# Front weights in halves, gate banks waited for one by one, and the last norm shared by ScalarE and VectorE

## The chip, the cores and the metric

The kernel runs on one core of one Trainium2 chip. The metric is the device time of one execution in microseconds (us). Times inside the kernel are read from a profile of one execution and count from the start of its span.

Engines: PE is TensorE (matrix products), ACT is ScalarE, DVE is VectorE, POOL is GpSimd, SP is the engine that issues nearly all transfers (DMAs). A name with q at its end (SPq, PEq) is that engine's instruction queue, and PEld is the loading of TensorE's stationary operand.

## The reference

One decoder block on 256 tokens of width 1024, in float32:

```python
mod = silu(c) @ w_ada + b_ada                     # six rows of 1024: shift, scale, gate, twice
h = rmsnorm(x, g_pre_mix) * (1 + sc1) + sh1
z = h @ w_in                                      # 1024 x 5632: q, k, v | pool input | two gates
q, k = partial_rope(q, k)
a = softmax(q0 k0) - lam * softmax(q1 k1)         # differential attention, 8 heads, causal
o = rmsnorm(a @ v, g_subln) * (1 - lam_init)
y_a, y_b = o @ w_proj_a, multiscale_pool(u) @ w_proj_b
x = x + gt1 * rmsnorm((sigmoid(ga) * y_a + sigmoid(gb) * y_b) @ w_out, g_post_mix)
h = rmsnorm(x, g_pre_ffn) * (1 + sc2) + sh2
f = moe(h)                                        # top 4 of 32 experts, 1024 -> 2 x 1024 -> 1024
x = x + gt2 * rmsnorm(f, g_post_ffn)              # the last norm
```

## The kernel before

The tokens are two tiles (`tt`) of 128. Every engine has its own program, written out in order; semaphores tie them together, and the order of the code is the order on the engine.

**Front.** The dense weights come as 26 chunks (`CHUNKS`) of eight k-tiles by 512 columns (2048 KB), one transfer each, into a ring of three slots. SP issues them in order (`load`), each after the chunk that used its slot has been consumed (`wait_used`). The first four are columns of `w_ada` (`mod(0)` to `mod(3)` below): PE waits for a chunk (`wait_chunk`), multiplies it with silu(c) in 16 passes (`modulation`, L625), ACT copies the row to SBUF, PE turns it into columns (`to_columns`, L635), and DVE makes shift and scale of them (L1403). The 16 passes put eight k-tiles on four quarters of the array's columns, so they run in two turns of four k-tiles. DVE then modulates the normed and turned x into `hT` (L1410).

**Input projection.** For precision each product with `w_in` is split: ACT rounds a quarter of a chunk (two k-tiles) into `p_hi` (`rounded_quarter`, L1087), DVE makes the rest `p_lo` (`split_rest`, L1421), and PE runs three products of hi and lo parts (`split_quarter`, L648 to L650), into one PSUM bank for each tile. `p_hi` and `p_lo` are rings of three quarters. `hT` is split in the same way into `hT_hi` (ACT) and `hT_lo` (DVE). Chunks 0 to 6 of `w_in` are used ahead of the attention, with six later chunks of `w_ada` between them.

**Attention.** 16 units of one head and one tile run in a pipeline. In pass i PE does `scores(i)`, one quarter of the last four `w_in` chunks (`late_quarter(i)`, the gates, into banks 6 and 7), `turn_probs(i-1)` and `values(i-2)`. After four quarters ACT takes tanh of the two gate banks (`gates_out`, L1165), one instruction for each; PE's next `late_quarter` writes the same banks, so in passes 4, 8 and 12 it waited for both:

```python
                if i % QUARTERS == 0 and i:
                    pe.wait_ge(gates_copied, NT * i // QUARTERS)
```

On ACT `gates_out` stands ahead of the pass's other work and behind the copies of `values(i-3)` (`o_sq`, `o`).

**Experts.** Work comes in 37 items of up to 64 tokens of one expert. An expert's weights are 12 units of 1024 KB in a ring of one expert; a unit is loaded when PE has used the one before it in its place (`unit_done`, L509 on SP, L900 on PE). A chunk of `w_ada` for the last gate is computed inside the last item.

**Last norm.** PE's last `scatter` (L933) leaves the sum of the experts in four PSUM banks, two for each tile. ACT squares a tile of 1024 columns with a running sum (L1332), then DVE multiplies it with the gate row (L1846), then DVE computes the inverse root of both tiles in 13 small steps (`inverse_rms`: an integer guess and three Newton steps), then multiplies and adds x (L1850), tile by tile; SP stores each tile with one transfer of 512 KB (L592).

## Time and profile before

| | |
|---|---|
| time before, median of 3 runs | 1358.49 us (1357.9 to 1358.81) |
| time of the profiled execution | 1356.42 us |
| its span in the trace | 1353.9 us |
| busy share of the span | PE 91%, PEld 40%, DVE 27%, ACT 19%, POOL 2% |
| moved by DMA | 470.42 MB, mean 347 GB/s |
| mean granted clock of TensorE | 0.988 of full speed |

The span runs from the first to the last instruction; the time has some 2.5 us more around it. A busy share is a mean over stages with different limits: here a front that waits for weights, a dense stage up to about 300 us, an expert stage, and a tail of a few us. In the rows of the trace "[1.99 <-DMA x]" behind an instruction is how long its engine had been idle just before it and what ended that.

### The profile page before, as it was taken

How to read it: one execution, taken by the hardware profiler on the slowest of the kernel's cores; microseconds unless marked ns; L12 is line 12 of the kernel's file. 1: busy time of each engine (PE TensorE's matmuls, PEld its weight loads, DVE VectorE, ACT ScalarE, POOL GpSimd, SP SyncE). 2: the span in 40 equal slices, each digit the busy share in tenths (PEclk: the TensorE clock that was granted, in tenths of full speed). 3: DMA queues.
4: the chain of work that ended last, by engine and by line, in shares of the span. 5: the costliest groups of instructions: out<-in, count | busy, mean ns of one | idle time of the engine just before them, and what ended most of it. 6: DMA issues, size and time to landing. Idle time of an engine off the chain costs nothing.

```text
span 1353.9 us, 20521 instructions
## 1 busy us (share of the span) xinstructions
PE 1235.1 (91%) x7543; PEld 537.6 (40%) x7544; DVE 359.5 (27%) x884; ACT 263.5 (19%) x623; POOL 27.1 (2%) x24
## 2 busy tenths in 40 slices
PE   4899999979999999988889998888899988889995
PEld 1677676643343334323223332232333322323431
DVE  2553777372211121111111121111121111111113
ACT  1444564241111111111111111111111111111111
POOL 0007000000000000000000000000000000000000
PEclk9899999979999999999999999999999999999998
DMA  8988635653999799999997999999799999997994
GB/s 329 349 320 295 218 125 188 247 162 125 396 409 410 284 395 410 409 410 409 410 410 292 410 409 410 409 410 409 317 382 410 410 410 410 410 410 288 410 409 173
DMA packets 138017, 470.42 MB, mean 347 GB/s; under 512 B 9021, under 2 KB 9610, under 8 KB 137866
## 3 DMA queue, kind: packets, MB, share of 16 engines
q1 hardware_dynamic: 137610, 468.93, 89.3%
q10 hardware_dynamic: 384, 1.18, 0.2%
q8 instruction: 14, 0.23, 0.1%
q14 instruction: 9, 0.07, 0.0%
HBM read 469.04 MB, written 1.05 MB: 347 GB/s over the span
## 4 chain that ended last, share of the span: by engine, by line
PE 48%; SPq 27%; DMA 20%; issue 3%; DVE 1%; ACT 1%; DVEq 0%; ACTq 0%
SPq L509 25%; PE ps L900 25%; DMA ring<-in_w_exp_dram 17%; PE pss L648 3%; PE pss L650 2%; PE pss L649 2%; PE pss L830 2%; PE ps L892 2%; PE pss L933 1%; PE ps L648 1%; PE pss L615 1%; DMA ring<-in_w_ada_dram 1%; PE ps L650 1%; PE ps L625 1%; PE ps L649 1%
## 5 line engine op out<-in xcount | busy, mean ns | idle before, releaser
L900 PE MATMUL ps<-ring,xe 128*64 128x512 f32 x2368 | 547.6, 599 | 43.7 <-DMA ring<-in_w_exp_dram 40.9
L900 PEld LDWEIGHTS ps<-ring,xe 128*64 128x64 f32 x2368 | 159.0, 136 | 360.3 <-issue 233.0
L900 PE MATMUL ps<-ring,aT 128*64 128x512 f32 x1184 | 274.0, 598 | 24.9 <-DMA ring<-in_w_exp_dram 24.5
L1805 DVE TENSOR_SCALAR zg<-ps 128x256 f32<-128x256 f32 x74 | 31.4, 425 | 487.6 <-PE ps L900 487.6
L900 PEld LDWEIGHTS ps<-ring,aT 128*64 128x64 f32 x1184 | 80.0, 136 | 185.5 <-issue 144.9
L1291 ACT ACTIVATE sg<-zg 128x256 f32<-128x256 f32 x74 | 30.9, 417 | 442.2 <-DVE zg L1805 442.2
L1833 DVE SCALAR_TENSOR_TENSOR ye_lo<-ps,wslot,ye_hi 128x512 fp32r<-128x512 f32 x37 | 27.8, 751 | 318.7 <-ACT ye_hi L1320 318.7
L1087 ACT ACTIVATE aT<-ps 128x256 f32<-128x256 f32 x74 | 28.4, 384 | 283.1 <-PE ps L924 283.1
L1421 DVE TENSOR_TENSOR p_lo<-ring,p_hi 128x1024 fp32r<-128x1024 f32 x52 | 65.2, 1259 | 57.5 <-ACT p_hi L1087 57.5
L648 PE MATMUL pss<-p_hi,hT_hi 128*128 128x512 f32 x144 | 59.2, 411 | 5.4 <-DVE p_lo L1421 5.4
L1087 ACT ACTIVATE p_hi<-ring 128x1024 fp32r<-128x1024 f32 x52 | 54.6, 1060 | 45.5 <-PE pss L650 30.8
L892 PE MATMUL ps<-onehot,hp 128*128 128x64 bf16 x1776 | 59.0, 194 | 1.1 <-DVE onehot L1695 1.1
L892 PEld LDWEIGHTS ps<-onehot,hp 128*128 128x128 bf16 x1776 | 57.9, 99 | 1.6 <-DVE onehot L1695 1.2
L649 PE MATMUL pss<-p_lo,hT_hi 128*128 128x512 f32 x144 | 56.8, 394 | 0.0
L650 PE MATMUL pss<-p_hi,hT_lo 128*128 128x512 f32 x144 | 56.7, 394 | 0.0
L1320 ACT ACTIVATE ye_hi<-ps,wslot 128x512 fp32r<-128x512 f32 x37 | 25.4, 687 | 111.7 <-PE ps L900 111.7
L924 PEld LDWEIGHTS ps<-consts,act_t 128*128 128x128 f32 x148 | 14.9, 141 | 60.0 <-issue 60.0
L1810 DVE TENSOR_TENSOR zg<-zg,sg 128x256 f32<-128x256 f32 x74 | 31.5, 425 | 11.2 <-ACT sg L1291 8.2
L933 PE MATMUL pss<-ye_hi,selT 64*128 64x512 f32 x148 | 33.0, 442 | 1.6 <-DVE ye_lo L1833 1.6
L648 PEld LDWEIGHTS pss<-p_hi,hT_hi 128*128 128x128 f32 x144 | 27.4, 190 | 14.7 <-issue 6.8
L924 PE MATMUL ps<-consts,act_t 128*128 128x128 f32 x148 | 32.4, 301 | 0.0
L1812 DVE SCALAR_TENSOR_TENSOR act_t<-zu,zg 128x256 f32<-128x256 f32 x74 | 31.4, 425 | 2.5
(277 smaller groups left out, 867.4 us busy)
## 6 DMA issues: line engine op xcount, KB each, us to landing
ring<-in_w_exp_dram SPq DMA_DIRECT2D x384, 1024.0 KB, 18.2
ring<-in_w_in_dram SPq DMA_DIRECT2D x11, 2048.0 KB, 10.8
ring<-in_w_ada_dram SPq DMA_DIRECT2D x10, 2048.0 KB, 8.6
ring<-in_w_proj_a_dram SPq DMA_DIRECT2D x2, 2048.0 KB, 8.4
ring<-in_w_out_dram SPq DMA_DIRECT2D x2, 2048.0 KB, 7.6
gate_w<-in_w_ada_dram SPq DMA_DIRECT2D x2, 2048.0 KB, 10.7
ring<-in_w_proj_b_dram SPq DMA_DIRECT2D x1, 2048.0 KB, 7.5
x<-in_x_dram SPq DMA_DIRECT2D x2, 512.0 KB, 9.8
```

Of the source, the lines that this page charges most:

```text
L509: sp.dma_start(unit(j), src.rearrange("a (k p) n -> p (a k) n", p=P)).then_inc(unit_loaded[j], 16)
L648: nc.tensor.matmul(dst(tt), hi[:, k, rows_of], w_h, start=(k == 0), stop=False)
L649: nc.tensor.matmul(dst(tt), hi[:, k, rows_of], w_l, start=False, stop=False)
L650: last = nc.tensor.matmul(dst(tt), lo[:, k, rows_of], w_h, start=False, stop=(k == KD - 1))
L892: last = nc.tensor.matmul(bank(b)[:, k * SLOTS:(k + 1) * SLOTS], hp[:, part, tt, k * P:(k + 1) * P], onehot[:, tt, 0:SLOTS], start=(part = ...
L900: last = nc.tensor.matmul(bank(b)[tile * SLOTS:(tile + 1) * SLOTS, :], lhs, rhs[:, cols + tile * COLS:cols + (tile + 1) * COLS], start=sta ...
L924: last = nc.tensor.transpose(bank(7)[:, at:at + P], act_t[:, part, b * P:(b + 1) * P], ident)
L933: last = nc.tensor.matmul(bank(tt * 2 + half)[:, :], selT[own, tt * P:(tt + 1) * P], part[own, :], start=False, stop=last_one and part is ...
L1087: return nc.scalar.activation(dst, src, ACT.Copy)
L1421: nc.vector.tensor_tensor(p_lo[q % Q_RING], ring[:, slot_of(n), own], p_hi[q % Q_RING].bitcast(F32), ALU.subtract).then_inc(quarter_split, 1)
L1805: nc.vector.tensor_scalar(zg[:, :], z[:, 0:COLS:2], LIMIT, None, ALU.min).then_inc(gate_ready, 1)
L1810: nc.vector.tensor_tensor(zg[:, :], zg[:, :], sg[:, :], ALU.mult).then_inc(g_act_ready, 1)
```

## The change

Three places change, with no effect on each other's data.

1. Each of the 26 front chunks comes in two transfers, k-tiles 0 to 3 and 4 to 7, each with a semaphore of its own. `modulation` takes the k-tiles of the first half in its first turn, and waits for the second half only ahead of its second turn. `rounded_quarter` waits for the half that holds its quarter.
2. In passes 4, 8 and 12 of the attention `late_quarter` waits for bank 6 ahead of its first six products and for bank 7 ahead of the other six, and `values(i-2)` stands ahead of it instead of behind `turn_probs(i-1)`.
3. The last norm works on halves of 512 columns, each one PSUM bank: while ACT squares one bank of a tile, DVE multiplies the other one with the gate row, and then they change places. ACT loads the table with the root ahead of its squares, and takes the root of the mean; DVE makes one Newton step of it. The output is stored in four transfers of 256 KB.

```diff
-        slot_loaded = [sem(f"slot{s}_loaded") for s in range(NSLOT)]
+        slot_loaded = [[sem(f"slot{s}_half{h}_loaded") for h in range(2)] for s in range(NSLOT)]
...
                 dst = ring[:, slot_of(n), :].rearrange("p (k n) -> p k n", k=shape)
-                sp.dma_start(dst, source(kind, b)).then_inc(slot_loaded[slot_of(n)], 16)
+                src = source(kind, b)
+                for h in range(2):
+                    ks = slice(h * shape // 2, (h + 1) * shape // 2)
+                    sp.dma_start(dst[:, ks, :], src[:, ks, :]).then_inc(slot_loaded[slot_of(n)][h], 16)
...
-            for tt in range(NT):
-                sp.wait_ge(y_ready, tt + 1)
-                sp.dma_start(out[0, tt * P:(tt + 1) * P, :], y_sb[:, tt, :]).then_inc(stored, 16)
-            sp.wait_ge(stored, 16 * NT)
+            for i in range(2 * NT):
+                tt, half = i // 2, i % 2
+                own = slice(half * COLS, (half + 1) * COLS)
+                sp.wait_ge(y_ready, i + 1)
+                sp.dma_start(out[0, tt * P:(tt + 1) * P, own], y_sb[:, tt, own]).then_inc(stored, 16)
+            sp.wait_ge(stored, 16 * 2 * NT)
...
                 for turn_ in range(KD // TILES):
+                    if n is not None:
+                        wait_chunk(n, (turn_,))
                     for tile in range(TILES):
-                        k = tile * (KD // TILES) + turn_
+                        k = turn_ * TILES + tile
...
                 for tt in range(NT):
+                    if freed is not None:
+                        pe.wait_ge(gates_copied, freed + tt + 1)
...
             def late_quarter(i):
-                if i % QUARTERS == 0 and i:
-                    pe.wait_ge(gates_copied, NT * i // QUARTERS)
-                split_quarter(LATE_QUARTER + i, hT_hi, hT_lo, lambda tt: bank(6 + tt))
+                split_quarter(LATE_QUARTER + i, hT_hi, hT_lo, lambda tt: bank(6 + tt),
+                              NT * (i // QUARTERS - 1) if i % QUARTERS == 0 and i else None)
...
+                chunk_ends = 0 < i < UNITS and i % QUARTERS == 0
+                if chunk_ends:
+                    values(i - 2)
                 if i < UNITS:
                     late_quarter(i)
...
-                if i >= 2:
+                if i >= 2 and not chunk_ends:
                     values(i - 2)
...
-                if q % QUARTERS == 0:
-                    act.wait_ge(slot_loaded[slot_of(n)], 16 * loads_up_to(n))
+                if q % 2 == 0:
+                    act.wait_ge(slot_loaded[slot_of(n)][q % QUARTERS // 2], 16 * loads_up_to(n))
...
+            nc.scalar.activation(sq_root[:, :], ident[:, 0:1], ACT.Sqrt)
             for tt in range(NT):
-                act.wait_ge(tile_summed, tt + 1)
-                nc.scalar.activation(y_squares[:, tt, :], ps_s[tt][:, :, :].rearrange("p a b -> p (a b)"), ACT.Square,
-                                     accum_out=st[:, 6 + tt:7 + tt]).then_inc(y_squared, 1)
+                for i, half in enumerate((0, 1)):
+                    act.wait_ge(tile_summed, tt + 1)
+                    if i:
+                        act.wait_ge(y_gained, 2 * tt + 1)
+                    nc.scalar.activation(y_squares[:, tt, half * COLS:(half + 1) * COLS], bank(2 * tt + half)[:, :],
+                                         ACT.Square, accum_out=y_ss[:, tt, half:half + 1]).then_inc(y_squared, 1)
+            act.wait_ge(y_mean, 1)
+            nc.scalar.activation(y_root[:, :], y_ss[:, :, 0], ACT.Sqrt).then_inc(y_rooted, 1)
...
             for tt in range(NT):
-                dve.wait_ge(y_squared, tt + 1)
-                step(nc.vector.tensor_tensor(y_sb[:, tt, :], ps_s[tt][:, :, :].rearrange("p a b -> p (a b)"),
-                                             gt[:, 1, :], ALU.mult))
-            inverse_rms(st[:, 6:6 + NT], D, EPS)
+                for i, half in enumerate((1, 0)):
+                    own = slice(half * COLS, (half + 1) * COLS)
+                    dve.wait_ge(tile_summed, tt + 1)
+                    if i:
+                        dve.wait_ge(y_squared, 2 * tt + 1)
+                    nc.vector.tensor_tensor(y_sb[:, tt, own], bank(2 * tt + half)[:, :], gt[:, 1, own], ALU.mult
+                                            ).then_inc(y_gained, 1)
+            v_, r_, t_ = (root[:, k, 0:NT] for k in range(3))
+            dve.wait_ge(y_squared, 2 * NT)
+            step(nc.vector.tensor_tensor(v_, y_ss[:, :, 0], y_ss[:, :, 1], ALU.add))
+            nc.vector.tensor_scalar(y_ss[:, :, 0], v_, 1.0 / D, EPS, ALU.mult, ALU.add).then_inc(y_mean, 1)
+            dve.wait_ge(y_mean, 1)
+            dve.wait_ge(y_rooted, 1)
+            step(nc.vector.reciprocal(r_, y_root[:, :]))
+            step(nc.vector.scalar_tensor_tensor(t_, r_, -0.5, r_, ALU.mult, ALU.mult))
+            step(nc.vector.tensor_tensor(t_, t_, y_ss[:, :, 0], ALU.mult))
+            step(nc.vector.scalar_tensor_tensor(r_, t_, 1.5, r_, ALU.add, ALU.mult))
+            dve.wait_ge(y_gained, 2 * NT)
             for tt in range(NT):
-                nc.vector.scalar_tensor_tensor(y_sb[:, tt, :], y_sb[:, tt, :], st[:, 6 + tt:7 + tt], x[:, tt, :],
-                                               ALU.mult, ALU.add).then_inc(y_ready, 1)
+                for half in range(2):
+                    own = slice(half * COLS, (half + 1) * COLS)
+                    nc.vector.scalar_tensor_tensor(y_sb[:, tt, own], y_sb[:, tt, own], r_[:, tt:tt + 1], x[:, tt, own],
+                                                   ALU.mult, ALU.add).then_inc(y_ready, 1)
```

Order of instructions, as the two programs have it. The names are those of tiles and semaphores in the code.

PE at the start, before: the first two chunks of `w_ada` (slots 1 and 2 of the ring), each with one wait.

```order
L625 MATMUL pss<-ring,silu_rep 32x512 [waits slot1_loaded,silu_ready]
L625 MATMUL pss<-ring,silu_rep 32x512 x7
L625 MATMUL pss<-ring,silu_rep 32x512 [waits slot2_loaded]
L625 MATMUL pss<-ring,silu_rep 32x512 x7
L609 MATMUL ps<-consts,qk 128x128 [waits xn_ready]
```

PE at the same place, of the change.

```order
L638 MATMUL pss<-ring,silu_rep 32x512 [waits slot1_half0_loaded,silu_ready]
L638 MATMUL pss<-ring,silu_rep 32x512 x3
L638 MATMUL pss<-ring,silu_rep 32x512 [waits slot1_half1_loaded]
L638 MATMUL pss<-ring,silu_rep 32x512 x3
L638 MATMUL pss<-ring,silu_rep 32x512 [waits slot2_half0_loaded]
L638 MATMUL pss<-ring,silu_rep 32x512 x3
L638 MATMUL pss<-ring,silu_rep 32x512 [waits slot2_half1_loaded]
L638 MATMUL pss<-ring,silu_rep 32x512 x3
L620 MATMUL ps<-consts,qk 128x128 [waits xn_ready]
```

Half of a chunk's instructions now stand ahead of the wait for its second half; none is added (an instruction here is one of the trace's two passes).

PE in pass 4 of the attention, before, from the end of pass 3: scores (L726), then the gate product (L648 to L650).

```order
L615 MATMUL ps<-v,attT 128x128 [waits o_copied,attT_ready]
L615 MATMUL ps<-v,attT 128x128
L726 MATMUL pss<-qkT 128x128 [waits scores_copied]
L726 MATMUL pss<-qkT 128x128
L648 MATMUL ps<-p_hi,hT_hi 128x512 [waits quarter_split,gates_copied]
L649 MATMUL ps<-p_lo,hT_hi 128x512
L650 MATMUL ps<-p_hi,hT_lo 128x512
```

PE at the same place, of the change (L626 is values, L739 scores, L663 to L665 the gate product).

```order
L626 MATMUL ps<-v,attT 128x128 [waits o_copied,attT_ready]
L626 MATMUL ps<-v,attT 128x128
L739 MATMUL pss<-qkT 128x128 [waits scores_copied]
L739 MATMUL pss<-qkT 128x128
L626 MATMUL ps<-v,attT 128x128 [waits o_copied,attT_ready]
L663 MATMUL ps<-p_hi,hT_hi 128x512 [waits gates_copied,quarter_split]
L664 MATMUL ps<-p_lo,hT_hi 128x512
L665 MATMUL ps<-p_hi,hT_lo 128x512
L663 MATMUL ps<-p_hi,hT_hi 128x512
L664 MATMUL ps<-p_lo,hT_hi 128x512
L665 MATMUL ps<-p_hi,hT_lo 128x512
L663 MATMUL ps<-p_hi,hT_hi 128x512 [waits gates_copied]
```

The value product of the unit before last stands ahead of the gate product, and the gate product has a second wait after six of its twelve instructions.

ACT at the end of the program, of the change, from the last instruction of the last item on; before, only the two squares of 128x1024 stood behind `ye_hi`.

```order
L1335 ACTIVATE ye_hi<-ps,wslot 128x512 [waits unit_done]
L1345 ACT_TABLE_LOAD
L1345 ACTIVATE sq_root<-consts 128x1
L1351 ACTIVATE ring,y_ss<-pss 128x512 [waits tile_summed]
L1351 ACTIVATE ring,y_ss<-pss 128x512 [waits y_gained,tile_summed]
L1351 ACTIVATE ring,y_ss<-pss 128x512 [waits tile_summed]
L1351 ACTIVATE ring,y_ss<-pss 128x512 [waits y_gained,tile_summed]
L1354 ACTIVATE y_root<-y_ss 128x2 [waits y_mean]
```

A table load, a root of one column, four half squares and a root of two columns stand where two whole squares stood; every second square waits for DVE's product out of the same bank.

## Rows read from the trace of the kernel before

**Rows 1.** The page's part on the chain that ended last, shares by engine

```profile
PE 48%; SPq 27%; DMA 20%; issue 3%; DVE 1%; ACT 1%; DVEq 0%; ACTq 0%
```

**Rows 2.** Waits of SP's queue, 320 to 1320 us: total, times, longest

```profile
SPq L509 <- PE ps L900: 219.4, 98, 18.8
```

**Rows 3.** Waits of PE, 320 to 1320 us: total, times, longest

```profile
PE ps L900 <- DMA ring<-in_w_exp_dram: 65.4, 106, 0.7
```

**Rows 4.** Timeline of the front: start us, us, engine, line, operation

```profile
20.69 3.34 PE L625 MATMUL pss<-ring,silu_rep 128*32 128x512 f32 x16 [5.33 <-DMA ring<-in_w_ada_dram]
...
31.54 1.92 PE L625 MATMUL pss<-ring,silu_rep 128*32 128x512 f32 x16 [1.99 <-DMA ring<-in_w_ada_dram]
...
36.81 0.63 ACT L1087 ACTIVATE hT_hi<-hT 128x512 fp32r<-128x512 f32 x1 [2.69 <-DVE hT L1410]
...
38.33 1.06 ACT L1087 ACTIVATE p_hi<-ring 128x1024 fp32r<-128x1024 f32 x1 [0.88 <-DMA ring<-in_w_in_dram]
...
39.41 1.23 DVE L1421 TENSOR_TENSOR p_lo<-ring,p_hi 128x1024 fp32r<-128x1024 f32 x1 [1.13 <-ACT p_hi L1087]
...
40.78 0.76 PE L648 MATMUL pss<-p_hi,hT_hi 128*128 128x512 f32 x1 [5.45 <-DVE p_lo L1421]
```

**Rows 5.** Front by stretches: stretch, length, PE, PEld, DVE, ACT, POOL busy, PEclk, DMA, GB/s

```profile
36.00:39.00 3.00, 0.00 (x0) 0.00 (x0) 2.28 (x5) 1.30 (x2) 0.00 (x0) 0.71 1.05 387
...
42.00:45.00 3.00, 3.00 (x10) 2.33 (x10) 3.00 (x6) 1.79 (x3) 0.00 (x0) 0.65 0.50 179
```

**Rows 6.** Timeline of ACT, fourth chunk of w_in

```profile
72.35 2.01 ACT L1087 ACTIVATE p_hi<-ring 128x1024 fp32r<-128x1024 f32 x2 [4.15 <-DMA ring<-in_w_in_dram]
```

**Rows 7.** Chain around 77 us, first product with that chunk: start us, us

```profile
77.11 0.43 PE pss L648
```

**Rows 8.** Waits of PE, 40 to 330 us: total, times, longest

```profile
PE ps L648 <- ACT gates L1165: 3.5, 3, 1.2
```

**Rows 9.** Timeline around pass 4 of the attention

```profile
160.65 0.27 ACT L1087 ACTIVATE qk<-ps 128x128 f32<-128x128 f32 x1
160.80 1.09 ACT L1165 ACTIVATE gates<-ps 128x512 f32<-128x512 f32 x2
...
161.94 0.50 PE L648 MATMUL ps<-p_hi,hT_hi 128*128 128x512 f32 x1 [1.18 <-ACT gates L1165]
...
165.00 0.39 PE L615 MATMUL ps<-v,attT 128*128 128x128 f32 x2
...
165.32 0.70 PE L726 MATMUL pss<-qkT 64*128 64x256 f32 x4
```

**Rows 10.** Timeline of the tail

```profile
1341.85 1.02 ACT L1332 ACTIVATE ring<-pss 128x1024 f32<-128x1024 f32 x1 [1.61 <-PE pss L933]
...
1343.07 2.48 DVE L1846 TENSOR_TENSOR ring<-pss,gt 128x1024 f32<-128x1024 f32 x2 [2.04 <-ACT ring L1332]
...
1348.17 2.48 DVE L1850 SCALAR_TENSOR_TENSOR ring<-ring,st,x 128x1024 f32<-128x1024 f32 x2
1349.48 1.55 SPq L592 DMA_DIRECT2D out_dram<-ring  x2
```

**Rows 11.** Chain near 285 us, a square of 512 columns and reading its sum

```profile
285.46 0.70 ACT gates L1216 x2
```

**Rows 12.** Timeline of DVE, 290 to 293 us, mean ahead of a root to next product

```profile
290.61 0.15 DVE L1658 TENSOR_SCALAR root<-st 128x1 f32<-128x1 f32 x1
...
291.88 1.41 DVE L1618 SCALAR_TENSOR_TENSOR qk<-qk,st,hT 128x512 f32<-128x512 f32 x2
```

**Rows 13.** Timeline of ACT, table load in front of an exponential

```profile
295.81 1.28 ACT L1249 ACT_TABLE_LOAD   x1
297.11 0.53 ACT L1249 ACTIVATE ex<-logit,negtop 128x32 f32<-128x32 f32 x2
```

**Rows 14.** The two stores of the output (L592)

```profile
DMA to landing us min/median/max: 2.7/2.7/2.8
```

**Rows 15.** Transfers of expert weights, 320 to 1320 us, in 40 slices

```profile
GB/s 112 411 410 410 409 264 367 409 410 410 410 409 410 410 410 381 278 409 410 409 410 410 409 409 410 410 247 410 409 410 409 410 409 410 409 410 243 412 410 409
```

More of the change, by code:

```diff
@@ L193, in block_kernel @@
         st = sb("st", [P, 16])
+        y_ss = sb("y_ss", [P, NT, 2])
+        y_root = sb("y_root", [P, NT])
         silu_rep = sb("silu_rep", [P, KD, P // TILES])
@@ L465, in block_kernel @@
         stored = sem("stored")
+        y_gained = sem("y_gained")
+        y_mean = sem("y_mean")
+        y_rooted = sem("y_rooted")
         gate_loaded = sem("gate_loaded")
@@ L599, in chunk, with wait_chunk @@
                 return ring[:, slot_of(n), :].rearrange("p (k n) -> p k n", k=k)
-            def wait_chunk(n):
-                pe.wait_ge(slot_loaded[slot_of(n)], 16 * loads_up_to(n))
+            def wait_chunk(n, halves_of=(0, 1)):
+                for h in halves_of:
+                    pe.wait_ge(slot_loaded[slot_of(n)][h], 16 * loads_up_to(n))
             def turn(src, done, group, b):
@@ L637, in to_columns, with split_quarter @@
                 return last
-            def split_quarter(q, hi, lo, dst):
+            def split_quarter(q, hi, lo, dst, freed=None):
                 quarter = q % QUARTERS
@@ L663, in _ @@
             for n in range(len(ADA_COLS)):
-                wait_chunk(n)
                 modulation(n, n).then_inc(mod_done, 1)
@@ L675, in later @@
                 n = CHUNKS.index(("ada", ADA_LATER[f]))
-                wait_chunk(n)
                 if f >= 2:
```

## The prediction

> **What bounds the kernel now.** I read the chain that ended last first. By engine it gives PE 48%, SP's queue 27% and DMA 20% [rows 1]; ACT and DVE together have 2%, so a wait on them is worth something only where the chain passes through them. Then I read who waits for whom in the expert stage, which is nearly three quarters of the span: SP's queue waits for PE's use of a unit (219.4 us in all) [rows 2], and PE waits for units (65.4 us, at most 0.7 us at a time) [rows 3]. Both are waits of one upon the other. Nothing in that stage hangs on a fixed time: if the dense stage ends earlier, transfers and products both begin earlier by as much. The same holds for SP's issues before it, which wait for PE or DVE. So a microsecond saved ahead of 300 us on PE's chain should be a microsecond at the end, and the tail counts in full.
>
> Three stretches of that chain are touched. In the front PE waits for chunk 3 until 31.54, ACT waits 0.88 us for the first chunk of w_in until 38.33, and PE starts its dense work at 40.78, after 5.45 us of idling [rows 4]. From 40 to 330 us PE waits for no transfer; among its waits are three for the tanh of the gates, 3.5 us in all [rows 8]. The tail is DVE's: products, 13 small steps, two last products, stores [rows 10].
>
> **Front, part by part.** The queue is full there (DMA share 1.05, 387 GB/s) [rows 5], so a chunk's second half lands when the whole chunk landed, and its first half earlier by the time of 1 MiB: 1.049 MB at 387 GB/s is 2.7 us. For chunk 3 this means that 8 of its 16 passes are done before 31.54, and the other 8 take 1.92 / 2 = 0.96 us. Shift, scale and hT come 0.96 us earlier: `hT_hi` runs on ACT from 35.85 to 36.48 instead of from 36.81 (0.63 us) [rows 4]. ACT's next instruction is the first `p_hi`; its half landed at 38.3 - 2.7 = 35.6, so it waits for nothing and starts at 36.50 instead of 38.33, 1.83 us earlier. DVE's `p_lo` follows: it waited 1.13 us for `p_hi` [rows 4], and since DVE's own work moves by 0.96 us and `p_hi` by 1.83, 1.13 - 0.87 = 0.26 us of that wait is left, so `p_hi` still sets it. PE starts at 38.95. **Gain 1.83 us.** Bounds: nothing, if the halves land together; and 1.6 us more, if TensorE's clock stayed up through the shorter pause. It fell from 2.4 to 1.2 GHz in the pause (a mean of 0.71 of full speed in 36 to 39 us) and is back within 42 to 45 us, where a mean of 0.65 makes 2.1 us of half speed [rows 5]; from 40.78 to 44.1 that is 3.3 us of products at half pace, 1.65 us lost. The pause shrinks only from 5.4 to about 4.5 us, so I take no gain there.
>
> What is late next? The chunks behind share the full queue, which does not get faster. The one that comes last for its use is the fourth of w_in: ACT waits for it until 72.35, and its `p_lo` is done at about 74.7 (`p_hi` 1.06, `p_lo` 1.23, hand-overs) [rows 4, 6]; PE uses it at 77.11 [rows 7]. PE now wants it at 75.28, so 0.5 us would be left even of a whole chunk, and its first half comes 2.7 us earlier. The second half's quarters are not wanted until two quarters later. SP's 26 extra issues cost nothing on the chain: they stand ahead of a full queue, and x, which they push back by one issue, is followed by work with slack.
>
> **Attention.** In pass 4 the scores end at 161.94 - 1.18 = 160.76. ACT copies o until 160.92 and takes both tanh from 160.80 in 1.09 us; PE starts 0.05 us after the second one [rows 9]. With a wait for each bank the gate product may start after the first tanh, at about 160.80 + 0.6 + 0.05 = 161.45, which gains 0.5 us; its first six products, half of the twelve that fill nearly all of 161.94 to 165.00, take some 1.4 us, so bank 7 is free long before they end. The value product now stands in the gap: it needs o copied (160.92), and its two passes, 0.32 us from start to the next instruction's start [rows 9], end at about 161.3, ahead of the first tanh. It is no longer paid for behind `turn_probs`, which gains 0.3 us. Queued behind the moved product are the gate product, which would have waited anyway, and `turn_probs(3)`, whose input DVE has ready by then. So 0.8 us in each of passes 4, 8 and 12: **gain 2.4 us**. Bounds: 0.9 us (the value product alone) and 3.5 us (the whole wait).
>
> **Tail.** ACT is free 1.61 us ahead of the first square at 1341.85 [rows 10]. Into this gap goes the table load, 1.28 us [rows 13], and a root of one column, about 0.2 us: 1341.75, so it is just covered; with 0.1 us of cover, any longer switch is paid in full. Then four rounds in which ACT squares one bank and DVE multiplies the other. A square of 512 columns with its sum takes 0.70 us [rows 11], a DVE operation of 512 columns 1.41 / 2 = 0.70 us [rows 12]: 4 x 0.70 = 2.8, to 1344.65. The sum of the halves costs one small step. Such steps take (1348.17 - 1345.55) / 13 = 0.20 us [rows 10], so the mean starts at 1344.87. From a mean's start over ACT's root and one Newton step to the next product it took 291.88 - 290.61 = 1.27 us [rows 12]; that puts the last products at 1346.14 instead of 1348.17, 2.03 us earlier. Four halves take 2 x 1.41 = 2.82 us against 2.48 [rows 10, 12], so the last one ends at 1348.96 instead of 1350.65. That is 1.7 us. The last store is half as large: its 262 KB less take 0.65 us at 401 to 410 GB/s [rows 15], out of 2.7 us from issue to landing [rows 14]. **Gain 2.35 us**; bounds 1.7 (the smaller store lands no sooner) and 2.7 (the halves overlap as the whole ones do).
>
> On the table load the row and a rule part. The row shows 1.28 us and the exponential 0.02 us behind it [rows 13]. The Trainium skill, "ScalarE: Activation LUTs", section "What ACT_TABLE_LOAD costs", puts a switch at about 2.66 us, 1.28 of load and 1.38 of drain. By that figure the first square would start about 1.05 us later and the sum below would be 5.55 us. The row goes into the sum.
>
> **The sum.** 1.83 + 2.4 + 2.35 = 6.6 us. Against the profiled execution this is 1356.42 to 1349.8, or 1353.9 to 1347.3 of span. The profiled execution lies 2.07 us under the median of the timed runs; a difference carries over, so the forecast is 1358.49 - 6.6 = **1351.9 us**. What a measurement of this kernel can tell from no change is about 0.2%, 2.7 us.
>
> **The rivals.**
>
> The front gains nothing (18%). Either the halves of a chunk land together, or the split modulations leave PE such pauses that they run at the lower clock. Chunk 1 ran so: 3.34 us for 16 passes against 1.92 us for chunk 3 [rows 4]; 8 passes at that pace take 1.67, 0.71 us more, and the column products behind them, some 1 us, would double. That eats the 0.96 us, and `p_hi` with it. Against it: the queue takes transfers in order, and PE's pause ahead of chunk 3, 1.99 us before the change without loss of pace [rows 4], becomes shorter. The time would be 1358.49 - 4.75 = 1353.7.
>
> ACT's hand-over in the tail is longer (6%): a drain beside the load, or roots and sums that cross more slowly than in rows 12. For it speaks that only 0.1 us of cover is left. A delay of 1.05 us in front of the first square gives 1352.95.
>
> The front slows down (5%). Each transfer may cost the queue a fixed time that the next does not hide. An upper bound from rows is what a store takes beyond moving its bytes: 2.7 - 1.3 = 1.4 us [rows 14, 15]. Chunk 3's second half then lands 4 x 1.4 later; the fourth chunk of w_in, eight extra transfers behind, would miss its use. With p us for each transfer the whole change comes to -6.6 + 4p, and from p = 0.8, where that chunk's 3.2 us of margin are gone, to about -9.8 + 8p: even at p = 1.23, slower by 1.4 us (1359.9) at p = 1.4, by over 0.2% from p = 1.57. Against it: expert weights come in transfers of just this size, and hold 409 to 411 GB/s in slice after slice [rows 15], more than the front's 387; a cost of 0.1 us would show as 4%. The Trainium skill, "DMA: Bandwidth & Descriptors", section "Anatomy of one DMA", fits 2.0 us and the bytes for each transfer that GpSimd issues; if all of the 2.0 us were paid here, the time would be about 1364.7. Rows 15 show that transfers in a queue hide it.
>
> The clock stays up in the front (6%): 1350.3.
>
> **How the numbers follow.** The forecast as worked out has 62%, the rivals 18, 6, 5 and 6%, and 3% is left for what I have not thought of. The forecast's own range is 1350.8 to 1353.0. The whole range takes in the clock at the low end, and the front without gain with the attention's low bound half taken at the high end: 1349.6 to 1354.8. All cases but the slow front and part of the rest are faster by more than 2.7 us: 0.91 faster, 0.05 within 0.2%, 0.04 slower.
>
> **What would show it.** Front: no idle time of ACT for w_in ahead of the first `p_hi`, PE's first split product at about 38.95, chunk 3's passes in two groups with a pause between. Attention: PE's three waits for the gates down from 1.18 us to about 0.2 each, with a wait of 0.2 for the copy of o ahead of the value product. Tail: the last products from about 4.3 us after the first square, against 6.3. Expert stage: as long as before, from PE's first L900 to its last L933. The prediction is wrong if that stage takes the gain back, if the first p_hi waits as before, or if the table load ends after the first square could start.

## The result and the profile after

The changed kernel takes 1347.32 us (median of 7 runs, 1345.48 to 1352.19); the kernel before, run beside it, 1357.18 (7 runs, 1354.05 to 1358.81). The ratio is 0.9938, 95% interval 0.9923 to 0.9953: **8.4 us faster**, where 6.6 were forecast. The time lies under the range (1349.6 to 1354.8). The forecast was 1351.9, so the time came 4.6 us lower. Of these, 1.3 are the base: the forecast was counted from 1358.49, the median of three runs, and more runs of the same kernel put it 1.3 us lower. Another 1.8 are gain beyond the 6.6, by the ratio. The other 1.5 are between the ratio and the two medians, which lie 9.9 us apart; they are inside the interval of 6.4 to 10.4 us.

The profiled span is 1345.5 us, against 1353.9. This table says where the 8.4 us between the two profiled executions lie; every row is a difference of start times in the two timelines.

| stretch | before, us | after, us | difference | forecast |
|---|---|---|---|---|
| start to first split product | 40.78 | 40.50 | -0.28 | -1.83 |
| to the late product's first quarter | 104.64 | 105.41 | +0.77 | 0 |
| attention, to the first item (passes 4, 8, 12) | 157.46 | 155.56 | -1.90 | -2.4 |
| first item to the keys' product | 3.98 | 2.06 | -1.92 | 0 |
| keys to the last scatter | 1034.22 | 1031.19 | -3.03 | 0 |
| last scatter to the end | 12.82 | 10.78 | -2.04 | -2.35 |

So everything ahead of the first item and the tail together gave 3.5 us in this pair, and the two stretches in which nothing was edited gave 5. The chain of the changed kernel, in the page's part on it, has the shares of [rows 1] with some of the queue's wait gone over to PE:

```profile
PE 52%; SPq 25%; DMA 19%; issue 2%; DVE 1%; ACT 1%; DVEq 0%; ACTq 0%
```

**Front.** The timeline of the changed kernel; it answers to [rows 4].

```profile
19.55 1.93 PE L638 MATMUL pss<-ring,silu_rep 128*32 128x512 f32 x8 [5.22 <-DMA ring<-in_w_ada_dram]
22.25 1.93 PE L638 MATMUL pss<-ring,silu_rep 128*32 128x512 f32 x8 [0.77 <-DMA ring<-in_w_ada_dram]
...
31.67 1.06 PE L638 MATMUL pss<-ring,silu_rep 128*32 128x512 f32 x8
33.10 1.06 PE L638 MATMUL pss<-ring,silu_rep 128*32 128x512 f32 x8 [0.36 <-DMA ring<-in_w_ada_dram]
...
38.05 1.04 ACT L1102 ACTIVATE p_hi<-ring 128x1024 fp32r<-128x1024 f32 x1
...
40.50 0.76 PE L663 MATMUL pss<-p_hi,hT_hi 128*128 128x512 f32 x1 [4.46 <-DVE p_lo L1442]
```

The reader is to see that ACT's `p_hi` has no idle time ahead of it any more, that chunks 1 and 3 run in two groups of 8, the first of chunk 1 2.70 us ahead of the second, and that the second half of chunk 3 came at 33.10, 1.56 us later than the whole chunk before (31.54). From that landing to the first split product it is 7.40 us; the forecast had 38.95 - 31.54 = 7.41. The steps behind the landing took as long as forecast, and the landing was late in this execution. The 0.77 us that were lost next, on the way to the late product, go with TensorE's clock: it came back to 2.4 GHz 4.9 us behind the first split product, and 3.3 us before the change (stretches below), and the 1.6 us more at half pace cost 0.8.

**Attention.** Waits of PE between 37 and 325 us (total, times, longest); the wait for the gates of [rows 8] is gone and a smaller one stands in its place:

```profile
PE ps L626 <- ACT qk L1102: 0.9, 3, 0.3
```

Pass 4 in the timeline, answering to [rows 9]:

```profile
160.78 0.49 PE L739 MATMUL pss<-qkT 64*128 64x128 f32 x4
...
161.15 0.27 ACT L1102 ACTIVATE qk<-ps 128x128 f32<-128x128 f32 x1
161.31 1.09 ACT L1180 ACTIVATE gates<-ps 128x512 f32<-128x512 f32 x2
...
161.56 0.46 PE L626 MATMUL ps<-v,attT 128*128 128x128 f32 x2 [0.29 <-ACT qk L1102]
...
162.05 0.47 PE L663 MATMUL ps<-p_hi,hT_hi 128*128 128x512 f32 x1
```

From one scores to the next, pass 4 takes 4.40 us instead of 5.05: 0.65 us, and so in passes 8 and 12. The value product stands in the gap as forecast, but ACT gives it o only at 161.42, so the gate product starts behind it at 162.05 and not behind the first tanh.

**Tail.** The timeline, answering to [rows 10]:

```profile
1333.90 1.28 ACT L1345 ACT_TABLE_LOAD   x1
...
1335.19 0.20 ACT L1345 ACTIVATE sq_root<-consts 128x1 f32<-128x1 f32 x1
...
1335.50 0.60 ACT L1351 ACTIVATE ring<-pss 128x512 f32<-128x512 f32 x1
...
1335.57 2.01 DVE L1871 TENSOR_TENSOR ring<-pss,gt 128x512 f32<-128x512 f32 x3 [0.91 <-PE pss L948]
...
1338.12 0.69 DVE L1871 TENSOR_TENSOR ring<-pss,gt 128x512 f32<-128x512 f32 x1 [0.55 <-ACT ring L1351]
...
1338.92 0.17 DVE L1876 TENSOR_SCALAR y_ss<-root 128x2 f32<-128x2 f32 x1
...
1340.21 2.74 DVE L1887 SCALAR_TENSOR_TENSOR ring<-ring,root,x 128x512 f32<-128x512 f32 x4
1340.99 2.32 SPq L602 DMA_DIRECT2D out_dram<-ring  x4
```

The table load ends 0.01 us ahead of the root, and the first square follows the last scatter's start by 0.78 us, as before (0.77): it is covered. The Trainium skill, "ScalarE: Activation LUTs", section "What ACT_TABLE_LOAD costs", adds a drain of 1.38 us to the load; the trace has the load's 1.28 us and the root 0.01 us behind it.

**The first expert item.** PE's rows here, with the product for the keys, which stands behind the item's first eight weight products. Before:

```profile
302.88 0.64 PE L900 MATMUL ps<-b1p,pickc 96*64 96x512 bf16 x2 [0.37 <-ACT xe L1087]
303.28 3.65 PE L900 MATMUL ps<-ring,xe 128*64 128x512 f32 x8
306.86 0.25 PE L958 MATMUL pss<-key_diag,ones 32*32 32x32 f32 x2
```

After:

```profile
301.47 0.41 PE L915 MATMUL ps<-b1p,pickc 96*64 96x512 bf16 x2 [0.37 <-ACT xe L1102]
301.69 1.91 PE L915 MATMUL ps<-ring,xe 128*64 128x512 f32 x8
303.53 0.24 PE L973 MATMUL pss<-key_diag,ones 32*32 32x32 f32 x2
```

The same eight products take 1.91 instead of 3.65 us: TensorE runs at 2.4 instead of 1.2 GHz (a granted clock of 1.00 instead of 0.50, stretches below). Nothing in the edit touches them. This, and the 3.03 us between the keys and the last scatter, was to be explained.

### The profile page after: what moved, and what is told of

Read it like the earlier page. It is cut to its first block, busy times and chain, and to the rows that moved or that the text cites. A ratio compares the mean times of both kernels' runs of the same rounds, so it can differ in the third digit from the quotient of the medians.

```text
span 1345.5 us, 20573 instructions
## 1 busy us (share of the span) xinstructions
PE 1237.0 (92%) x7543; PEld 539.9 (40%) x7544; DVE 358.8 (27%) x881; ACT 265.6 (20%) x630; POOL 27.1 (2%) x24
## 3 DMA queue, kind: packets, MB, share of 16 engines
q10 hardware_dynamic: 384, 1.18, 0.2%
## 4 chain that ended last, share of the span: by engine, by line
PE 52%; SPq 25%; DMA 19%; issue 2%; DVE 1%; ACT 1%; DVEq 0%; ACTq 0%
PE ps L915 28%; SPq L514 22%; DMA ring<-in_w_exp_dram 17%; PE ps L907 3%; PE pss L663 3%; PE pss L664 3%; PE pss L665 2%; PE pss L845 2%; PE ps L663 1%; PE pss L626 1%; PE pss L948 1%; PE ps L665 1%; PE ps L638 1%; PE ps L664 1%; DMA ring<-in_w_ada_dram 1%
## 5 line engine op out<-in xcount | busy, mean ns | idle before, releaser
L663 PE MATMUL pss<-p_hi,hT_hi 128*128 128x512 f32 x144 | 59.4, 413 | 4.5 <-DVE p_lo L1442 4.5
L665 PE MATMUL pss<-p_hi,hT_lo 128*128 128x512 f32 x144 | 57.0, 396 | 0.0
L1831 DVE TENSOR_TENSOR zg<-zg,sg 128x256 f32<-128x256 f32 x74 | 31.5, 425 | 11.3 <-ACT sg L1306 10.1
L663 PEld LDWEIGHTS pss<-p_hi,hT_hi 128*128 128x128 f32 x144 | 27.6, 192 | 13.8 <-issue 5.8
## 6 DMA issues: line engine op xcount, KB each, us to landing
x<-in_x_dram SPq DMA_DIRECT2D x2, 512.0 KB, 10.4
```

The lines of the kernel that those rows point to most:

```text
L663: nc.tensor.matmul(dst(tt), hi[:, k, rows_of], w_h, start=(k == 0), stop=False)
L665: last = nc.tensor.matmul(dst(tt), lo[:, k, rows_of], w_h, start=False, stop=(k == KD - 1))
L1831: nc.vector.tensor_tensor(zg[:, :], zg[:, :], sg[:, :], ALU.mult).then_inc(g_act_ready, 1)
```

## The experiments

Each kernel was timed against the kernel before. Differences in us are the ratio times 1357. Two theories stand against each other at first: **A**, that the 5 us are the chip's variation from execution to execution, and **B**, that the change made them.

**The kernel before again.** No edit.

> The kernel before, unchanged. Theory A (the parts of the change save 3.5 us, and the other 5 us of the two profiled spans are the chip's own variation from execution to execution): the first item's head is 2 us shorter, or items 4 and 9 of the expert stage last about 26 instead of 28.2 and 27.5 us, in some of the executions of this kernel too, so this profile should differ from the first by 1 us or more in at least one of these three. Theory B (the other 5 us come of the change): the front's marks within 0.2 us, item 0 at 29.8, item 4 at 28.2, item 9 at 27.5 again. Timed against itself: 0 within 0.2%.

Ratio 0.9995 (0.9986 to 1.0004). The first item's keys come 3.98 us behind its start again, so this did not vary. The four items in which the products catch up with the transfers (4, 9, 18 and 27, counted from 0) last 27.33, 27.38, 27.22 and 27.44 us, against 28.18, 27.50, 26.55 and 26.66: single items differ by 0.8 us with no edit. The front's split product came at 41.52 instead of 40.78. Neither theory's mark was met: no one of the three places differs by 1 us, as A wanted, and the front differs by more than the 0.2 us of B.

**The parts alone.** The front's edit, shown by its core:

```diff
+                for h in range(2):
+                    ks = slice(h * shape // 2, (h + 1) * shape // 2)
+                    sp.dma_start(dst[:, ks, :], src[:, ks, :]).then_inc(slot_loaded[slot_of(n)][h], 16)
...
+                    if n is not None:
+                        wait_chunk(n, (turn_,))
```

> Front halves alone. Theory A: the first split product at 40.5, the first quarter for the late product 0.5 us later than before, and the whole within 0.2% of before (+0.5 us). Theory B1 (the other 5 us come of the halves, through transfers that reach the DMA engines more evenly): 4 to 5 us faster, with items 4 and 9 at 26 us.

Ratio 0.9992 (0.9981 to 1.0004): 1.1 us faster, between 2.6 faster and 0.5 slower. The first split product at 39.06, not at 40.5: 1.7 us earlier than before, as the prediction had it. Theory A took one late landing for the rule. B1 falls too: the 4 to 5 us lie outside the interval. By the timed runs alone this edit is not told apart from nothing.

The attention's edit:

```diff
+                    if freed is not None:
+                        pe.wait_ge(gates_copied, freed + tt + 1)
...
+                chunk_ends = 0 < i < UNITS and i % QUARTERS == 0
+                if chunk_ends:
+                    values(i - 2)
```

> Attention alone. Theory A: 1.9 us faster, all of it in passes 4, 8 and 12, and the first item begins 1.9 us earlier. Theory B2 (the expert stage gains because it begins earlier, whatever made it earlier): 1.9 us plus 3 to 5 in the first item and in items 4 and 9, so 5 to 7 us faster.

Ratio 0.9965 (0.9952 to 0.9978): **4.7 us faster** (3.0 to 6.5), with 1.9 us less from the first quarter of the late product to the first item, and keys 2.05 us behind it. Theory A's 1.9 us lie outside the interval; B2 named the first item rightly, whose clock gives 1.94 us more; its gain in items 4 and 9 (26.95 and 27.32) is 1.4 us against the first profile of before and 0.4 against the second, within what they vary by. What is left to explain is the first item's clock.

The tail's edit:

```diff
+            nc.scalar.activation(sq_root[:, :], ident[:, 0:1], ACT.Sqrt)
...
+                for i, half in enumerate((0, 1)):
+                    act.wait_ge(tile_summed, tt + 1)
```

> Tail alone. All theories: 2.0 us faster, from the last scatter to the end 10.8 instead of 12.8 us. The stages ahead of it are the program of before; theory A lets them differ by some us from profile to profile, theories B by less than 0.3 us.

Ratio 0.9977 (0.9964 to 0.9989): 3.1 us faster (1.5 to 4.9), with 10.84 us from the last scatter to the end. The three parts add up to 1.1 + 4.7 + 3.1 = 8.9 us, which is not told apart from the 8.4 of the whole.

**The changed kernel again, and two passes of the attention.** By now the question was whether the clock returns early by chance (V) or because the attention moved the work (C). The second kernel differs from the attention's edit by:

```diff
-                chunk_ends = 0 < i < UNITS and i % QUARTERS == 0
+                chunk_ends = 0 < i < UNITS - QUARTERS and i % QUARTERS == 0
...
+                if i == UNITS - QUARTERS:
+                    pe.wait_ge(gates_copied, NT * i // QUARTERS)
```

> The changed kernel, unchanged. Theory C (the attention's 1.93 us move the work ahead of the first expert item against the moments at which TensorE's clock is raised, and so give 1.93 us more there): keys 2.05 us behind the first item's start again, 3.98 never. Theory V (the clock's return falls by chance): 3.98 is as likely as 2.05. Both: the front's first split product 1.7 us earlier on the mean over executions, though one profile may miss it by 1.5 us, and the four items in which the products catch up with the transfers anywhere between 105 and 110 us in all. Whole: 8 us faster than before.

> The attention's edit in passes 4 and 8 alone; pass 12 as before. Both theories: 1.29 us from the two passes. Theory C: the clock is back earlier by one step or not at all, so the keys come 2.05 or 3.98 us behind the first item's start, and the whole is 1.3 or 3.2 us faster; with 2.05 less than the third pass is needed for the extra gain. Theory V: 2.05 or 3.98 by chance, which this run alone does not tell from C.

The changed kernel: 0.9939 (0.9925 to 0.9952), the first split product at 38.73. But its keys came 3.98 us behind the first item in this profile, and the item lasted 30.61 us, more than the 29.76 of before: theory C's "never" is refuted. Two passes: 0.9998 (0.9988 to 1.0007), so 0.3 us faster (1.6 faster to 1.0 slower) where they save 1.29; the 3.2 us that C allowed for are out. Item 0 lasts 30.58 us.

PE by stretches of 2 us (busy, granted clock, DMA share, GB/s) tells why. A stretch at 0.78 has the full clock for its last 0.56 x 2 = 1.12 us. Before:

```profile
43.00:45.00 2.00, 2.00 (x8) 0.73 0.54 192
...
304.00:306.00 2.00, 2.00 (x8) 0.50 1.05 406
306.00:308.00 2.00, 2.00 (x12) 0.78 1.07 391
```

After, first profile:

```profile
45.00:47.00 2.00, 2.00 (x10) 0.90 0.97 365
...
300.00:302.00 2.00, 1.63 (x23) 0.65 0.90 309
302.00:304.00 2.00, 2.00 (x12) 1.00 1.05 410
```

After, second profile:

```profile
41.00:43.00 2.00, 2.00 (x8) 0.74 0.50 165
...
302.00:304.00 2.00, 2.00 (x8) 0.50 1.07 412
304.00:306.00 2.00, 2.00 (x11) 0.78 1.03 397
```

Attention alone:

```profile
43.00:45.00 2.00, 2.00 (x7) 0.60 0.64 237
...
300.00:302.00 2.00, 1.51 (x22) 0.85 0.91 302
```

Two passes:

```profile
45.00:47.00 2.00, 2.00 (x7) 0.63 1.04 402
...
308.00:310.00 2.00, 2.00 (x8) 0.67 1.05 384
```

The clock comes back in the front at 44.1, 45.4, 42.0, 44.6 and 46.5 us, and a second time at 306.9, 301.4, 304.9, 300.6 and 309.3, ahead of the first item or inside it. That is 262.8 us later in three of them, and 256.0 in the first profile of the change and in the attention alone. Counted from the clock's return in the front, the second return comes at one of these two moments, while the first item begins earlier by what the attention saves:

| kernel | first item, us from the front's return | second return, us from it | us of low clock in item 0 | item 0 lasts, us |
|---|---|---|---|---|
| before | 258.8 | 262.8 | 4.0 | 29.76 |
| one pass | 257.8 | 262.8 | 5.1 | 30.22 |
| two passes | 257.0 | 262.8 | 5.8 | 30.58 |
| change, second profile | 257.0 | 262.8 | 5.9 | 30.61 |
| attention alone | 256.8 | 256.0 | 0 | 27.82 |
| change, first profile | 256.1 | 256.0 | 0 | 27.83 |

In the four profiles without the attention's edit the first item begins 258.4 to 258.8 us behind the front's return. With the second return at 262.8, an earlier item meets more of the low clock and gets longer, by nearly half of the added time; with the return at 256.0 the clock is up when the item begins, and it is 1.9 us shorter. The two profiles of the change differ here because the front's return came 4.9 us behind the first split product in the one and 3.3 in the other. What picks 256.0 or 262.8 was not tried: 256.8 and 257.0 lie close together. The Trainium skill, "TensorE: Matmul & The Clock Gate", section "What's actually happening", says that the window by which the gate works runs free of the program, so that a kernel shows different numbers of slow products from run to run. By that, the second return could fall anywhere against the first item. Our traces agree that it varies (two profiles of one kernel, 5.9 and 0 us of low clock in item 0), but the nine profiles without fillers show two distances alone: 262.8 us in seven and 256.0 in two.

**One pass, as a test of that table.**

```diff
-                chunk_ends = 0 < i < UNITS and i % QUARTERS == 0
+                chunk_ends = i == QUARTERS
...
+                if i in (2 * QUARTERS, 3 * QUARTERS):
+                    pe.wait_ge(gates_copied, NT * i // QUARTERS)
```

> The attention's edit in pass 4 alone. Theory P: the clock's return is a moment counted from its return in the front (262.8 us later in seven profiles), and the first item, 0.65 us earlier, runs 0.65 us longer at the low level: return 4.7 to 5.1 us behind its start (4.0 to 4.5 before, 5.8 with two passes), keys 3.98 behind it, item 0 longer by 0.3 us, the whole 0.3 us faster. A gain in proportion to the passes: 0.65 us by the passes, or 1.4 by a third of the 4.2 measured for all three.

(The seven profiles named there were six; this one is the seventh.) Ratio 0.9998 (0.9989 to 1.0006), 0.3 us faster (1.5 faster to 0.8 slower). PE's rows:

```profile
304.03 0.64 PE L906 MATMUL ps<-b1p,pickc 96*64 96x512 bf16 x2 [0.37 <-ACT xe L1093]
304.43 3.65 PE L906 MATMUL ps<-ring,xe 128*64 128x512 f32 x8
308.01 0.31 PE L964 MATMUL pss<-key_diag,ones 32*32 32x32 f32 x2
308.25 2.34 PE L906 MATMUL ps<-ring,xe 128*64 128x512 f32 x8
```

The stretches put the clock's returns at 46.3 and 309.1. Item 0 is 0.46 us longer (0.3 expected), the second return 5.1 us behind its start (4.7 to 5.1). Saving 0.65, 1.29 and 1.93 us gave 0.3, 0.3 and 4.7. The first two are not told apart from what the passes save; the third is, and it is out of proportion to them.

**The clock held up.** Fillers are products of constants into a PSUM bank that nobody reads, put into PE's pauses between the out product and the first item:

```diff
+            def keep_busy(times):
+                for _ in range(times):
+                    nc.tensor.matmul(bank(7)[:, 0:2 * P], ident, consts[:, 0:2 * P], start=True, stop=True)
...
             route(0)
+            keep_busy(3)
             sum_tiles(0)
+            keep_busy(9)
             turn_rows(1)
```

> The changed kernel with 25 products of 128 x 256 whose result nobody reads, in TensorE's pauses between the out product and the first expert item (3, 9, 1, 6, 4 and 2 of them). Theory C, as far as it says that the low clock costs time there: if the clock stays up, the 48 small products take 1.4 instead of 2.7 us, the transposes ahead of them 1.0 instead of 2.0, the routing 0.4 less twice, and the first item begins 2.5 to 3 us earlier, with keys 2.05 us behind it. If the clock falls all the same, the fillers take twice as long and the first item begins 0 to 1 us later. A theory by which the small steps of DVE and ACT set that stretch: under 1 us.

Ratio 0.9935 (0.9922 to 0.9949). The clock stayed up, keys 2.06 us behind the first item, the 48 small products took 1.56 us, but the item began only 0.2 us earlier against the late product, where 2.5 to 3 were expected: a filler took 0.46 us, and the nine of them held the transposes up until 288.33, with no idle time left ahead of these.

```profile
284.36 4.13 PE L886 MATMUL ps<-consts 128*128 128x256 f32 x18
```

(A filler is two instructions here.) With 12 fillers on the changed kernel (2, 4, 0, 3, 2 and 1 in place of 3, 9, 1, 6, 4 and 2), and with the same 12 on the kernel before:

```diff
-            keep_busy(3)
+            keep_busy(2)
             sum_tiles(0)
-            keep_busy(9)
+            keep_busy(4)
```

> The changed kernel with 12 fillers of 128 x 256 instead of 25 in the pauses ahead of the first expert item (2, 4, 0, 3, 2 and 1 of them). With 25 of them the clock stayed up, but a filler took 0.46 us, twice what was assumed, and the last of the 9 ended 1.5 us after its pause would have. If these 12 hold the clock as well: the first item begins 153.8 to 154.2 us behind the first quarter of the late product (155.6 in the changed kernel, 155.3 with 25 fillers), keys 2.05 us behind it; 1.5 us faster than with 25 and about 10 us faster than before. If the clock falls: as the changed kernel.

> The kernel before with the same 12 fillers and nothing of the change. Theory P (the attention's three passes give 1.93 us, and what more they gave came of the moment of the clock's return against the first item): with the clock held up, keys 2.05 us behind the first item, item 0 at 27.8 us instead of 29.8, and the first item 1.7 us earlier: 3.6 us faster than before. The changed kernel with the same fillers is then faster than this one by the front's 1.8 to 2.2, 1.93 and 2.04: 5.8 to 6.2 us. Theory N (the attention's edit shortens the first item by something else): keys 3.98 us behind the first item here too.

On the kernel before: 0.9976 (0.9966 to 0.9986), 3.3 us faster (1.9 to 4.6). Its profile has the full clock throughout, keys 2.05 us behind the first item, item 0 at 27.82 us, the item 1.77 us earlier against the late product: as theory P has it. So the low clock ahead of the first item and in it costs the kernel before some 3.3 us by the timed runs, and 1.94 + 1.77 = 3.7 by the profile. Its rows:

```profile
300.72 0.41 PE L907 MATMUL ps<-b1p,pickc 96*64 96x512 bf16 x2
300.93 1.91 PE L907 MATMUL ps<-ring,xe 128*64 128x512 f32 x8
302.77 0.24 PE L967 MATMUL pss<-key_diag,ones 32*32 32x32 f32 x2
```

On the changed kernel: 0.9941 (0.9927 to 0.9955), no better than without them, and 4.8 us ahead of the kernel before with the same fillers, not 5.8 to 6.2; with 1.9 and 1.4 us to either side of the two gains that decides little. In this profile the 12 did not hold the clock:

```profile
296.00:298.00 2.00, 1.86 (x17) 0.82 0.01 4
298.00:300.00 2.00, 2.00 (x42) 0.50 0.31 45
```

It fell ahead of the small products, and the item began 155.1 us behind the late product's first quarter instead of 153.8 to 154.2.

**The front's pause.** First with 6 fillers, on top of the 25:

```diff
             first_columns(len(ADA_COLS) - 1)
+            for i in range(6):
+                if i == 4:
+                    pe.wait_ge(quarter_rounded, 1)
+                nc.tensor.matmul(bank(1)[:, :], ident, consts[:, 0:COLS], start=True, stop=True)
```

> As the one with 25 fillers, and 6 products of 128 x 512 more in TensorE's pause ahead of the first split product (4 behind the columns, 2 behind the first rounded quarter). If the clock stays up there, the dense stage gains half of the time for which it ran at the low level, 1.7 to 2.4 us (3.3 to 4.9 us between the first split product and the clock's return in six profiles). If it falls all the same, the fillers end 0 to 0.7 us late: no gain or 0.7 us lost.

Ratio 0.9937 (0.9923 to 0.9950). The clock was low already when they began, and they delayed the first split product to 44.36 us, far beyond the 0.7 allowed for:

```profile
37.14 7.78 PE L690 MATMUL pss<-consts 128*128 128x512 f32 x12
```

Then with 30 smaller ones, from chunk 1 on, on top of the 12:

```diff
+                    if n == 1:
+                        stay_up(3, (9, 3)[turn_])
+                    if n == 3 and turn_:
+                        stay_up(1, 4)
...
+            stay_up(1, 10)
+            pe.wait_ge(quarter_rounded, 1)
+            stay_up(1, 4)
```

> As the changed kernel with 12 fillers, and 30 products of 128 x 128 in the front's pauses (9 and 3 ahead of the two halves of chunk 1, 4 ahead of the second half of chunk 3, 10 behind the last columns, 4 behind the first rounded quarter). The 6 fillers tried there ran at the low level and ended 4.5 us late. If the clock is up from chunk 1 on: chunk 1's passes in 1.07 us for 8 instead of 1.94, and 102.97 us from the first split product to the late product's first quarter instead of 104.6 to 105.4: 1.7 to 2.4 us faster than without them. If it is not: the fillers end up to 2 us late and the gain is 0 or less.

Ratio 0.9932 (0.9919 to 0.9946), 1346.31 us. Chunk 1's halves took 1.07 us each, and the way from the first split product to the late product's first quarter 103.2 us, but the split product came at 40.75, since chunk 3's second half (32.49) found the low clock. This is the lowest median of all kernels, and not told apart from the changed kernel (0.9938, 0.9939), nor from the 12 fillers alone (0.9941), against which 1.7 to 2.4 us were expected. The same 12 did not hold the clock throughout here either: the granted clock was 0.57 from 290 to 292 us and back at 1.00 ahead of the small products.

## Why the prediction missed

**The step that failed** is the sentence "So a microsecond saved ahead of 300 us on PE's chain should be a microsecond at the end", with "Nothing in that stage hangs on a fixed time". TensorE's clock ahead of the first item was a term that the sum did not have. PE has short pauses and small products there, the clock is low, and its return came 262.8 or 256.0 us behind its return in the front, not earlier by the 0.65 to 1.9 us that the passes saved. The rows to see it by were there: in the kernel before the first item's eight products took 3.65 us at a granted clock of 0.50. The prediction looked for the clock in the front alone. When the return falls ahead of item 0, the item gains 1.94 us (attention alone, first profile of the change); when it does not, the item loses 0.46 to 0.85 us of what was saved. That this clock costs time was tried by holding it up: the kernel before gains 3.3 us by 12 fillers and nothing else.

**Attention**, 2.4 forecast: 1.93 by its own passes, inside the bounds. The wait of 1.18 became one of 0.29, as said; the mis-sized term is 0.8 a pass, where 0.65 came, since the value product began 0.14 us behind the copy's end and held the gate product for 0.49. With the clock's 1.94 the edit comes to 3.9, inside the interval of the 4.7 measured (3.0 to 6.5).

**Front**, 1.83 forecast: 1.8 on the mean of the profiles, 0.28 in the one pair, and 1.1 by the timed runs, between 2.6 faster and 0.5 slower. With halves, the first split product came 7.40 us behind the landing of chunk 3's second half, in four profiles out of five. That half's products began at 33.10 once and between 31.33 and 31.76 in the four others. These are the split products of the kernels whose front has no filler:

| front | first split product, us | mean |
|---|---|---|
| whole chunks | 40.58, 40.78, 41.18, 41.52, 42.28, 42.45, 42.67 | 41.6 |
| halves | 38.73, 39.03, 39.06, 40.50, 41.66 | 39.8 |

The difference of the means is 1.8 us. It is also 1.7 between the profiles in which chunk 3 ran at the full clock and came before 32 us (40.58 and 40.78 against 38.73, 39.03 and 39.06). The profile of before happened to be a good one and that of the change a bad one. One row shows what the others of before paid, chunk 3's passes wholly or in part at the low clock (the kernel before again):

```profile
31.62 3.30 PE L625 MATMUL pss<-ring,silu_rep 128*32 128x512 f32 x16 [1.29 <-DMA ring<-in_w_ada_dram]
```

The rival that the halves land together is out, and so is the one of a fixed cost for each transfer: first halves came 2.7 us ahead of second ones, and second halves (31.3 to 31.8) no later than whole chunks (31.5 to 32.0), but for the one at 33.10. The split modulations at the low clock, the other form of the first rival, showed once in five (1.94 us for 8, and the product at 41.66).

**Tail**, 2.35 forecast: 2.04, within its bounds. The four rounds and the sum took 3.42 us from the first square to the mean instead of 3.02, because ACT's squares come 0.59 to 0.85 apart and DVE waits 0.55 for the last one; the four last products took 2.74 (2.82), and the stores landed 2.1 us after issue (2.05). The rival of a longer hand-over on ACT did not show.

**The expert stage**, "as long as before": 3.03 us shorter behind the keys in the pair, with no edit in it. All of it lies in the four items in which the products catch up with the transfers. Item 4 lasts from 407.84 to 436.02 before (28.18 us) and from 404.50 to 430.57 after (26.07).

In the fourteen profiles the four items sum to between 105.8 and 109.9 us: 108.9 and 109.4 for the kernel before, 105.8 and 108.1 for the changed one, 109.9 with the tail alone, 105.8 with two passes. That is scatter of 4 us within which the pair happened to differ by 3. It goes with the end of the stage's first row of transfers. DMA by stretches of 1 us (granted clock, share, GB/s) before:

```profile
460.00:461.00 1.00, 1.00 0.57 225
461.00:462.00 1.00, 1.00 0.28 115
462.00:463.00 1.00, 1.00 0.11 45
463.00:464.00 1.00, 1.00 0.06 25
```

After:

```profile
456.00:457.00 1.00, 1.00 0.97 389
457.00:458.00 1.00, 1.00 0.54 217
458.00:459.00 1.00, 1.00 0.10 41
459.00:460.00 1.00, 1.00 0.00 0
```

The rate dies away over four stretches in the one and over two in the other. The share is a mean over 16 DMA engines, so this fits engines of which some are done while others still move data. The extremes of the fourteen profiles go together: with the tail alone the rate also dies over four stretches (156, 98, 29 and 16 GB/s), and its item 4 is the longest, 28.42 us; the first profile of the change has the shortest end and the shortest item 4. That one makes the other is argued, not shown, and what sets the engines apart was not tried.

The sum by what was measured: 1.8 + 1.93 + 1.94 + 2.04 = 7.7 us with the early return, for 8.4 (6.4 to 10.4). With the late one it is 1.8 + 1.93 + 2.04 - 0.85 = 4.9, below that interval. So the early return is likely in most timed runs of the change, but only two of them were profiled, and they show one of each. How often it comes is not shown.

## What to carry to other kernels

Where TensorE comes out of a stretch at its low clock, read from the granted clock when it returns, and ask on which side of the return a saving leaves the work: the same edit was worth 0.3, 0.3 and 4.7 us for one, two and three of its passes. Take a second profile of the kernel before ahead of a forecast of a few microseconds: the first split product, and single items in which products catch up with transfers, each differ by some 2 us between executions. Plan a filler in TensorE's pause at the low clock, for that is the one it may meet: six of them took 7.78 us here.

## What the runs showed of the hardware

- TensorE's clock came back the second time 262.8 us behind its return in the front in seven profiles, and 256.0 in two (the nine without fillers), with 0 to 1.93 us saved in between.
- 12 fillers in pauses of 0.4 to 2.5 us held TensorE at 2.4 GHz in one kernel and not in two others (0.50 ahead of the first item in one, 0.57 from 290 to 292 us in the other); with 25 it stayed up in both kernels that had them.
- Two transfers of 1 MiB in place of one of 2 MiB cost nothing that shows in a full queue: the second halves of chunk 3 were used from 31.3 to 31.8 us in four profiles of five, whole chunks from 31.5 to 32.0.
- At the end of a long row of transfers the mean share of the DMA engines fell to nothing over 4 us (0.57, 0.28, 0.11, 0.06) in one profile and over 2 us in another.
